# The memory's norm formed beside the last branch pieces, with its squares added on VectorE

**Profiler page.** The page is one execution under the profiler, slowest core; times in us unless marked ns, Lnnn a source line. Parts: engine busy times, 40 slices in busy tenths (PEclk is TensorE's granted clock), DMA queues, the critical chain, the costliest instruction groups (busy, mean ns, idle before and its releaser), DMA issues.

```text
span 1522.4 us, 19946 instructions
## 1 busy us (share of the span) xinstructions
PE 1478.2 (97%) x7718; PEld 1240.0 (81%) x7718; DVE 605.0 (40%) x884; ACT 646.4 (42%) x941; POOL 715.6 (47%) x612
## 2 busy tenths in 40 slices
PE   8999999999999999999989999999999999999996
PEld 7899977888888888888956788888887888887885
DVE  6878456333333100522056311433336555653002
ACT  4453455544444322322255443443435455544321
POOL 3555216545454544555422453345436555555352
PEclk7999999999999999999999989999999999999998
DMA  8764133232322333235211231222322222222321
GB/s 348 276 241 162 30 98 105 83 111 83 110 83 86 94 97 93 73 111 142 94 42 56 104 110 64 84 83 87 112 79 84 87 106 89 104 80 93 94 89 60
DMA packets 27963, 160.77 MB, mean 106 GB/s; under 512 B 4824, under 2 KB 5080, under 8 KB 13176
## 3 DMA queue, kind: packets, MB, share of 16 engines
q1 hardware_dynamic: 25248, 151.08, 28.9%
q10 hardware_dynamic: 2648, 8.75, 2.1%
HBM read 157.04 MB, written 2.78 MB: 105 GB/s over the span
## 4 chain that ended last, share of the span: by engine, by line
PE 70%; issue 10%; POOL 9%; DVE 8%; ACT 2%; DMA 2%; POOLq 0%; SPq 0%; DVEq 0%; ACTq 0%
PE ps L1703 60%; POOL WL L799 8%; DVE ps L1252 2%; PE ps L1663 1%; DMA raw<-w_up_dram 1%; DVE dl L1341 1%; DVE xT L1335 1%; DVE ps L1332 1%; PE ps L1932 1%; PE ps L1951 1%; PE ps L1712 1%; PE ps L1964 1%; PE ps L1715 1%; DVE rope L1407 1%; PE ps L1713 1%
## 5 line engine op out<-in xcount | busy, mean ns | idle before, releaser
L761 POOL TENSOR_TENSOR WL<-raw,WH 128x512 fp32r<-128x512 f32 (+2 forms) x336 | 356.9, 1090 | 464.5 <-ACT WH L882 464.4
L1703 PE MATMUL ps<-hH,WH 128*128 128x512 f32 x1024 | 406.3, 397 | 0.9 <-POOL WL L799 0.9
L1703 PE MATMUL ps<-hH,WL 128*128 128x512 f32 x1024 | 399.4, 390 | 0.0
L1703 PE MATMUL ps<-hL,WH 128*128 128x512 f32 x1024 | 399.3, 390 | 0.0
L799 POOL TENSOR_TENSOR WL<-raw,WH 128x512 fp32r<-128x512 f32 x176 | 246.5, 1433 | 222.0 <-ACT WH L1047 222.0
L882 ACT ACTIVATE WH<-raw 128x1024 fp32r<-128x1024 f32 (+3 forms) x168 | 143.4, 881 | 228.7 <-PE ps L1703 217.3
L1703 PEld LDWEIGHTS ps<-hH,WH 128*128 128x128 f32 x1024 | 192.7, 188 | 45.6 <-issue 5.4
L1703 PEld LDWEIGHTS ps<-hH,WL 128*128 128x128 f32 x1024 | 192.6, 188 | 40.6
L1703 PEld LDWEIGHTS ps<-hL,WH 128*128 128x128 f32 x1024 | 192.8, 188 | 38.0
L1703 PE MATMUL ps<-hidH,WH 128*128 128x512 f32 x352 | 137.9, 392 | 1.1 <-POOL WL L799 1.1
L1703 PE MATMUL ps<-hidL,WH 128*128 128x512 f32 x352 | 137.0, 389 | 0.0
(11 more groups left out here) (292 smaller groups left out, 2312.4 us busy)
## 6 DMA issues: line engine op xcount, KB each, us to landing
raw<-w_up_dram SPq DMA_DIRECT2D x44, 1024.0 KB, 4.9
raw<-w_in_dram SPq DMA_DIRECT2D x36, 1024.0 KB, 4.9
adaw<-w_ada_dram SPq DMA_DIRECT2D x24, 1024.0 KB, 7.0
raw<-w_down_dram SPq DMA_DIRECT2D x16, 768.0 KB, 4.2
raw<-w_down_dram SPq DMA_DIRECT2D x16, 640.0 KB, 3.9
xT<-x_dram ACTq DMA_DIRECT2D x2, 2048.0 KB, 9.2
raw<-w_mem_kv_dram SPq DMA_DIRECT2D x4, 1024.0 KB, 4.8
raw<-w_out_dram SPq DMA_DIRECT2D x4, 1024.0 KB, 5.1
```

Source lines behind the costliest of these rows:

```text
L761: pool.tensor_tensor(WL[:, d % 2, ks, cols], raw[:, d % 2, ks, cols], WH[:, d % 2, ks, cols].bitcast(F32), ALU.subtract).then_inc(lo_done, 1)
L1703: mm = pe.matmul(out, lhs[x], rhs[y], start=(first and i == 0), stop=(last and i == 2))
```

**Old kernel.**

| what | before |
|---|---|
| time, median of 3 (range) | 1524.81 us (1524.11 to 1526.0) |
| the profiled execution: time, span | 1525.0 us, 1522.4 us |
| busy: TensorE, ScalarE, VectorE, GpSimd | 1478.2, 646.4, 605.0, 715.6 us |
| granted TensorE clock, mean | 0.983 |
| last score tile's exponentials, from | 846.29 us |
| issue of the memory's load; time to landing | 857.1 us; 4.7 us |
| squares on ScalarE: count, median, first to last start | 8, 416 ns, 874.6 to 879.1 us |
| first application on VectorE (of 8, median 479 ns) | 882.3 us |

**Computes.**

```python
def rmsnorm(x, g):
    y = x * lax.rsqrt(jnp.mean(x * x, axis=-1, keepdims=True) + RMS_EPS)
    return y * g

def memory_attention(qm, mem_n, w_mem_kv):       # mem_n: (1, 256, 1024), w_mem_kv: (1024, 2 * 512)
    mk, mv = jnp.split(mem_n @ w_mem_kv, 2, axis=-1)
    ...                                          # 4 heads of 128, softmax over the 256 vectors

y_c = memory_attention(qm, rmsnorm(mem, g_mem), w_mem_kv) @ w_mem_out
```

**Patch.** The load of the memory is issued behind the last scores instead of behind the last tile. ScalarE squares the memory in two instructions into a buffer of its own, VectorE adds the 8 tiles, and TensorE needs 2 matmuls for the sums in place of 16 (32 instructions in the profile). The sums stand behind four of the last ten pieces, the spread and the application behind three more. The normed memory gets buffers of its own. Unit 72 is copied and subtracted by rows, so that its product can follow k by k.

```diff
-BY_ROWS = [d + i for d in (D_IN,) + TWINS for i in (0, 1)]
+BY_ROWS = [d + i for d in (D_IN,) + TWINS for i in (0, 1)] + [D_KV]
...
-        memH = bufAH[:].rearrange("p c (e m) -> p (c e) m", e=2)
-        memL = bufAL[:].rearrange("p c (e m) -> p (c e) m", e=2)
+        memH = at("memH", [P, KD, MEM], 72, F32R)
+        memL = at("memL", [P, KD, MEM], 96, F32R)
+        mem_sq = at("mem_sq", [P, KD, MEM], 88)
+        mem_sum = at("mem_sum", [P, MEM], 16)
...
-        steps += attend(0, len(TILES2), pieces[:-10])
-        steps += [("mem_load",)] + sum(beside, []) + sum(turned_beside, [])
-        steps += [("squares", N_MEM, k) for k in range(KD)] + [("norm", N_MEM), ("apply", N_MEM)]
+        for step in attend(0, len(TILES2), pieces[:-10]):
+            steps += [step] + ([("mem_load",)] if step == ("front2", len(TILES2) - 1) else [])
+        steps += [("mem_squares",)] + sum(beside, []) + [("mem_sums",), ("norm", N_MEM)]
+        steps += sum(turned_beside[:3], []) + [("spread_mem",), ("apply", N_MEM)] + sum(turned_beside[3:], [])
...
             def mem_load():
-                sc.wait_ge(pv2_done, heads_before(len(TILES2)))
+                sc.wait_ge(s2_done, heads_before(len(TILES2)))
                 sc.dma_start(memT[:], a["mem_2"]).then_inc(mem_loaded, 16)
...
+            def mem_squares():
+                sc.wait_ge(mem_loaded, 16)
+                sc.wait_ge(pv2_done, heads_before(len(TILES2)))
+                for h in (0, 1):
+                    sc.activation(mem_sq[:, 4 * h:4 * h + 4, :], memT[:, 4 * h:4 * h + 4, :], ACT.Square).then_inc(mem_squared, 1)
+                link(sc.activation(small[:, 56:57], ones[:, 0:1], ACT.Sqrt))
...
+            def mem_squares():
+                ve.wait_ge(mem_squared, 2)
+                ve.tensor_reduce(mem_sum[:], mem_sq[:].rearrange("p k m -> p m k"), X, ALU.add).then_inc(mem_summed, 1)
...
+            def mem_sums():
+                pe.wait_ge(mem_summed, 1)
+                pe.wait_ge(s2_read, len(TILES2))
+                for t in range(MEM // P):
+                    mm = pe.matmul(ps[:, 5, 4 * t:4 * t + 1], mem_sum[:, t * P:(t + 1) * P], ones[:, 0:1],
+                                   start=(t == 0), stop=(t == MEM // P - 1))
+                mm.then_inc(mem_by_token, 1)
...
+                            if d == D_KV and k % 2 == 0:
+                                pe.wait_ge(lo_done, 4 * d + k // 2 + 1)
```

More of the change, by code:

```diff
@@ L145 @@
 SPLITS = {N_PRE1: 0, N_PREF1: 1, N_PRE2: 2, N_MEM: 3, N_PREF2: 4}
-SQUARED = {N_PRE1: 0, N_POST1: 1, N_POSTF1: 2, N_MEM: 3, N_POST2: 4, N_POSTF2: 5}
+SQUARED = {N_PRE1: 0, N_POST1: 1, N_POSTF1: 2, N_POST2: 3, N_POSTF2: 4}
 WHOLE = {N_PRE1: 0, N_MEM: 1}
@@ L399, in build @@
         mem_loaded = sem("mem_loaded")
+        mem_squared = sem("mem_squared")
+        mem_summed = sem("mem_summed")
+        mem_by_token = sem("mem_by_token")
         out_stored = sem("out_stored")
@@ L884, in squares @@
             def squares(n, k):
[L885 to L894, removed]
+                src, _ = norm_source[n]
+                sc.wait_ge(x_loaded, 16)
+                sc.activation(S1n[:, k, :], src[:, k, :], ACT.Square).then_inc(sq_ready, 1)
                 if k == KD - 1:
@@ L930, in norm @@
                 sc.wait_ge(weights_ready, 2)
-                sc.wait_ge(ss_added, KD * (SQUARED[n] + 1))
+                sc.wait_ge(*((mem_by_token, 1) if n == N_MEM else (ss_added, KD)))
                 sc.activation(nt[:, 0, 0:c], ps[:, 5, 0:4 * c].rearrange("p (t i) -> p t i", i=4)[:, :, 0], ACT.Sqrt,
@@ L1160, in mem_load @@
             def mem_load():
+                sc.wait_ge(s2_done, heads_before(len(TILES2)))
+                sc.dma_start(memT[:], a["mem_2"]).then_inc(mem_loaded, 16)
+            def mem_squares():
+                sc.wait_ge(mem_loaded, 16)
                 sc.wait_ge(pv2_done, heads_before(len(TILES2)))
-                sc.dma_start(memT[:], a["mem_2"]).then_inc(mem_loaded, 16)
+                for h in (0, 1):
+                    sc.activation(mem_sq[:, 4 * h:4 * h + 4, :], memT[:, 4 * h:4 * h + 4, :], ACT.Square).then_inc(mem_squared, 1)
+                link(sc.activation(small[:, 56:57], ones[:, 0:1], ACT.Sqrt))
             def evac_kv(d):
@@ L1183, in _ @@
                   "bias_fetch": bias_fetch, "bias_rows": bias_rows, "evac_in2": evac_in2, "bias_load": bias_load, "evac_br": evac_br,
-                  "front2": front2, "mid2": mid2, "hi2": hi2, "mem_load": mem_load,
+                  "front2": front2, "mid2": mid2, "hi2": hi2, "mem_load": mem_load, "mem_squares": mem_squares,
                   "evac_kv": evac_kv, "merge": merge})
@@ L1615, in _ @@
                   "bias_rows": bias_rows, "evac_in2": evac_in2, "evac_br": evac_br, "front2": front2, "scale2": scale2,
-                  "lo2": lo2, "merge": merge})
+                  "lo2": lo2, "mem_squares": mem_squares, "merge": merge})
         @block.tensor
@@ L1632, in squares, with spread_root @@
             def squares(n, k):
[L1633 to L1645, removed]
-            def norm(n):
-                if n == N_PRE1:
-                    pe.wait_ge(ident_loaded, 16)
+                if k % 2 == 0:
+                    return
+                pe.wait_ge(sq_paired, (k + 1) // 2)
+                for t in range(TT):
+                    mm = pe.matmul(ps[:, 5, 4 * t:4 * t + 1], S1n[:, k, t * P:(t + 1) * P], ones[:, 0:1],
+                                   start=(k == 1 and t == 0), stop=(k == KD - 1 and t == TT - 1))
+                mm.then_inc(ss_added, 2)
+            def mem_sums():
[5 more added lines that the diff above has]
+                mm.then_inc(mem_by_token, 1)
+            def norm(n):
+                if n == N_MEM:
+                    return
+                pe.wait_ge(ident_loaded, 16)
+                spread_root(n)
+            def spread_root(n):
                 pe.wait_ge(inverse_ready, WHOLE[n] + 1)
@@ L1752, in seg @@
                     pe.wait_ge(lo_done, 4 * d + (2 if k_from == 0 else 4))
-                elif k_from == 0 and not (m == 1 and reads_whole(d)):
+                elif k_from == 0 and not (m == 1 and reads_whole(d)) and d != D_KV:
                     pe.wait_ge(lo_done, 4 * d + (4 if reads_whole(d) or d in (D_DOWN1, D_DOWN1 + 1, D_DOWN2, D_DOWN2 + 1) else 2 * m + 2))
@@ L1973, in back2 @@
                     mm.then_inc(pv2_done, 1)
-            walk({"ada_turn": ada_turn, "warm": warm, "keep_on": keep_on, "squares": squares, "norm": norm, "sums": sums, "cross_sums": cross_sums,
+            walk({"mem_sums": mem_sums, "spread_mem": lambda: spread_root(N_MEM), "ada_turn": ada_turn, "warm": warm, "keep_on": keep_on, "squares": squares, "norm": norm, "sums": sums, "cross_sums": cross_sums,
                   "spread_y": lambda n: spread(n, 0), "spread_x": lambda n: spread(n, 1), "twin": twin, "seg": seg, "turn": turn, "pool": pool_step, "seed": seed, "front": front,
```

**Estimate beforehand.** TensorE's order of work was taken to bound the kernel where the change acts. The third key unit starts 8.5 us sooner and all behind it follows: 1524.8 - 8.5 = 1516.3 us, range 1513.3 to 1519.5.

**After the run.** The kernel needs nearly the same time, 0.41% less.

| | before | after |
|---|---|---|
| median of 5 runs (range), us | 1524.79 (1524.11 to 1526.0) | 1518.26 (1516.49 to 1521.14) |
| ratio, 95% interval | | 0.9959, 0.9946 to 0.9973 |
| the profiled execution: time, span, us | 1525.0, 1522.4 | 1521.14, 1519.3 |
| busy TensorE, ScalarE, VectorE, GpSimd, us | 1478.2, 646.4, 605.0, 715.6 | 1477.1, 646.0, 609.0, 716.0 |
| issue of the memory's load | 857.1 | 850.5 |

What follows compares the result with a forecast made beforehand.

Steps and rivals of the forecast that it cites:

- The first key product comes as soon as the pieces end, at the full clock: Behind the branch pieces: the 9.8 us gap goes, and the first key unit starts near 874.5 at full clock.
- The interruption for sums and spread: Within the branch pieces on TensorE: sums and spread interrupt them for about 0.9 us.
- GpSimd's three units and ScalarE's order hold back a part: Before the third key unit: GpSimd forms three units' low parts, 5.05 us each; start at 889.2, 8.5 us sooner.
- the low parts of unit 72: First key unit: copy from near 868.6, one copy of 1.07 us and 5.05 us on GpSimd give 874.8.
- ScalarE busy with sigmoid and copies until about 878: Ahead of the third key unit: gate's sigmoid, table load of 1.25 us and the norm's eight copies last until about 878.
- The rival: Middle of branch pieces: slow strided reduce on VectorE stalls TensorE, which loses its clock; about 1529 us; slower 0.02.
- All behind moves along, so 1516.3 us: Behind the third key unit: everything moves with its 8.5 us earlier start, 1524.8 - 8.5 = 1516.3 us.

Runs made afterwards that it cites:

- the repeated run: The changed kernel once more, no edit, against the kernel before: median of 5 runs 1516.74 us, ratio 0.9954.

**Why the prediction came true, and where it was off.**

The main cause of the measured outcome is the placing: TensorE no longer stands still for the memory's norm. Before, 9.8 us lay between the last branch product and the first key product; now branch products fill the time, and the first key product follows without idle time, 9.2 us sooner counted from the last tile of self attention. With all of the change but the placing (squares, sums, norm and application put back behind the last branch piece), the kernel took 1524.35 us (ratio to before 1.0001, interval 0.9992 to 1.0010).

Below, unit 74 is the third of the memory's four key and value units; from its start to the end every trace takes 624.7 to 625.4 us. The gain there adds up so: the gap of 9.8 us and the 1.9 us of the low clock behind it go, 0.56 us of sums and spread and some 2.9 us behind the first key product come back, which leaves 8.15 us.

- **The first key product comes as soon as the pieces end, at the full clock.** Right. The interruption for sums and spread was put at 0.9 us and measured 0.56 us (17.13 us in place of 16.57). The granted clock stays at 1.00 where, in the stretches from 874.40 and from 886.50, it was 0.64 and 0.87. What the low clock cost behind the gap is read from the kernel before with matmuls added in the gap: in its trace the first key unit ran at 1.00, and unit 74 followed the first key product after 12.45 us, in place of 14.32.
- **GpSimd's three units and ScalarE's order hold back a part.** Right. GpSimd must form the low parts of units 72 to 74 ahead of unit 74, behind ScalarE's sigmoid and copies. Unit 74 was forecast 8.5 us sooner and came 8.15 us sooner, in two profiles alike (33.53 and 33.55 us after the last tile's products started, before 41.68). It waits 1.45 us for GpSimd, and unit 73 waits 1.28 us. (For the low parts of unit 72 the forecast has 874.8 where its terms add up to 874.7; nothing rests on it.)
- **The cause of that part was named only in half.** The forecast had ScalarE busy with sigmoid and copies until about 878, a time for which it gave no sum, and GpSimd behind it. Counted from the last tile, ScalarE was free 0.2 us later than that, but in part by luck: about 1 us of it was a stall of VectorE that the forecast didn't name. With the first key unit copied and subtracted by columns again, as before the change, unit 74 started 1.9 us sooner and the kernel took 1514.96 us, beside 1516.74 us for the whole change. So forming that unit by rows, part of the change, costs time: ScalarE comes 1.0 us later to the sigmoid, and GpSimd is still at the unit when VectorE's first subtraction starts, which then takes 1.38 us in place of 0.42. It brought nothing in return, as the first key product came no sooner than by columns (17.13 and 17.15 us after the first branch piece).
- **The rival, a strided sum on VectorE so slow that TensorE stalls and the kernel takes about 1529 us.** The sum took 3.82 us, 1.9 times ScalarE's two passes of 2.00 us together, but ended at 867.54, 2.1 us before TensorE came to the sums at 869.66. It stalled nothing there:

```profile
863.72 3.82 DVE L1609 TENSOR_REDUCE mem_sum<-mem_sq 128x256 f32<-128x2048 f32 x1 [1.61 <-ACT mem_sq L1167]
```

- **All behind moves along, so 1516.3 us.** The step that was off is the sum's last, which put at nothing what varies ahead of the change: the change's place gives 8.15 us, the first comparison showed 6.5 (1518.26 us), a repeated one 7.9 (1516.74 against 1524.59). From unit 74 to the end it is 624.7 us before and 624.9 to 625.4 after, so nothing is lost behind. In the profile of the first comparison 4.4 us went ahead of the change, 4.15 of them between 241 and 253 us; from 230 to 265 us the granted clock was 0.80 instead of 0.95. The profile of the repeated run had its last tile in the same place as before. These are one execution of five each, and the others weren't traced. The gain of 8.15 us is a ratio of 0.9947, inside both intervals (0.9946 to 0.9973, 0.9940 to 0.9967). Which executions get such a stretch, and why, stays open.

**What to carry to other kernels.**

A chain that runs on the other engines while the bounding engine waits can be worth nearly its whole gap once it stands beside work that doesn't need it: here 9.2 of 9.8 us at the first product behind it. Fewer sums for the same chain in its old place were worth nothing here, as another engine's step took their time. After such a move, read which engine releases the next unit: here the in-order lists of ScalarE and GpSimd kept 2.9 us of what the move and the full clock would have given. And compare two traces from a common event near the change, not by their spans, or a clock stretch elsewhere is booked on the change.

**What the runs showed of the hardware.**

- VectorE's subtraction of two tensors in SBUF (128x256) took 1.38 us when it began while GpSimd worked at a subtraction of its own, and ended 0.28 us after GpSimd's four (874.28 + 5.04 = 879.32; 878.22 + 1.38 = 879.60); begun with GpSimd idle it took 0.42 us. The repeated run shows the same (1.39 us). The Trainium skill, page "SBUF — State Buffer", section "Who interferes with whom", says that a VectorE instruction with two SBUF inputs contends with a GpSimd instruction that reads SBUF; the trace agrees, with 1.38 us beside 0.42.
- A TensorE that is busy in the profile need not hold its clock: with added 128-column matmuls of ones between one-column sums it was busy 14.97 of 15.80 us in the one execution that was traced, and the granted clock of that stretch was 0.68, that is part of it at 1.2 GHz. In the branch pieces with 0.34 us of sums and the spread among them it was busy 17.10 of 17.10 us at 1.00.
- VectorE's sum over 8 tiles, reading 2048 elements per partition with a stride, took 3.82 us, where its maximum over two rows of 512 elements took 1.22 us: 1.87 ns per element beside 1.19. The sum also writes 256 results in place of two; how much of the difference is the stride isn't shown.
